# Another order for the small products of a state-space branch on TensorE

## What was changed

In all three functions the loop over the strips r becomes the innermost one, in `block_inputs` within the pairs (0, 2) and (1, 3) that were already there; r = 0 and 1 write to bank 4, r = 2 and 3 to bank 5. In `block_outputs` the four strips' products for the first output column range all stand ahead of those for the second.

```diff
                 for q in range(QUADS):
-                    for r in range(4):
-                        cols = slice(P * q + 32 * r, P * q + 32 * r + 32)
-                        for s in range(2):
+                    for s in range(2):
+                        for r in range(4):
+                            cols = slice(P * q + 32 * r, P * q + 32 * r + 32)
                             last = mm(ps[32 * r:32 * r + 32, 6, 32 * q:32 * q + 32], bb[:, 0, s, cols], c_t[:, s, cols],
                                       start=(s == 0), stop=(s == 1), skip_group_check=True)
...
-                for r in (0, 2, 1, 3):
-                    if r == 1:
+                for pair_ in ((0, 2), (1, 3)):
+                    if pair_[0]:
                         last.then_inc(bu_half, 1)
                         pe.wait_ge(bu_half, n + 1)
-                    rows = slice(32 * r, 32 * r + 32)
                     for s in range(2):
-                        c0 = T * (r % 2) + BLOCKS * s
                         for k, power in ((0, 1), (1, 0)):
-                            last = mm(ps[:, 4 + r // 2, c0:c0 + BLOCKS], b_pow[power][rows, s, q, :], u_v[rows, q, k, :],
-                                      start=(k == 0), stop=(k == 1), tile_position=(32 * r, 0), skip_group_check=True)
+                            for r in pair_:
+                                rows, c0 = slice(32 * r, 32 * r + 32), T * (r % 2) + BLOCKS * s
+                                last = mm(ps[:, 4 + r // 2, c0:c0 + BLOCKS], b_pow[power][rows, s, q, :], u_v[rows, q, k, :],
+                                          start=(k == 0), stop=(k == 1), tile_position=(32 * r, 0), skip_group_check=True)
...
-                for r in range(4):
-                    rows, cols = slice(32 * r, 32 * r + 32), slice(P * q + 32 * r, P * q + 32 * r + 32)
-                    for s in range(2):
+                for s in range(2):
+                    for r in range(4):
+                        rows, cols = slice(32 * r, 32 * r + 32), slice(P * q + 32 * r, P * q + 32 * r + 32)
                         mm(ps[rows, 6 + q // 2, c0 + 1:c0 + BLOCKS], c_t[:, 2 + s, cols], h[:, r, s, 0:BLOCKS - 1],
                            start=False, stop=(s == 1), skip_group_check=True)
-                    for s in range(2):
+                for s in range(2):
+                    for r in range(4):
+                        rows, cols = slice(32 * r, 32 * r + 32), slice(P * q + 32 * r, P * q + 32 * r + 32)
                         last = mm(ps[rows, 6 + q // 2, c0 + BLOCKS:c0 + T], c_t[:, s, cols], h[:, r, s, :],
                                   start=False, stop=(s == 1), skip_group_check=True)
```

## What the kernel has to compute

```python
def ssm_branch(u, ...):                     # u: (1, 256, 512)
    ug = u.reshape(1, 256, 32, 16)
    bu_re = einsum('bsgc,gpc->bsgp', ug, bb_re)
    bu_im = einsum('bsgc,gpc->bsgp', ug, bb_im)
    _, _, h_re, h_im = associative_scan(..., (a_re, a_im, bu_re, bu_im), axis=1)
    y = einsum('bsgp,gcp->bsgc', h_re, c_re) - einsum('bsgp,gcp->bsgc', h_im, c_im)
    y = gelu(y.reshape(1, 256, 512) + d * u)
    return y * sigmoid(y @ w_glu + b_glu)
```

## The kernel as it stood

| | before |
|---|---|
| median time of 3 runs | 1781.06 us |
| the profiled execution's own time | 1781.84 us |
| its span in the trace | 1780.0 us |
| mean granted clock of TensorE | 0.982 |
| TensorE matmul busy | 1724.8 us (97%), 9660 instructions |
| TensorE weight load busy | 1478.2 us (83%) |
| VectorE busy | 1471.1 us (83%) |
| ScalarE busy | 1093.1 us (61%) |
| chain that ended last, PE's share | 86% |
| block inputs, L1675 | 256 matmuls, median 270 ns each |
| block outputs, L1690 and L1693 | 128 and 128 matmuls, median 272 and 273 ns each |
| own block, L1647 | 128 matmuls, 196 ns each |

### One profiled run, no edit

How to read it: one execution, slowest core, us unless ns; L and a number is a source line. 1 busy time by engine, 2 the same in 40 slices (tenths; PEclk the granted TensorE clock), 3 DMA queues, 4 the chain that set the end, 5 groups by cost and what they waited for, 6 DMA issues and landing times.

```text
span 1780.0 us, 24645 instructions
## 1 busy us (share of the span) xinstructions
PE 1724.8 (97%) x9660; PEld 1478.2 (83%) x9660; DVE 1471.1 (83%) x1680; ACT 1093.1 (61%) x1153; POOL 161.4 (9%) x192
## 2 busy tenths in 40 slices
PE   8998999999999999889999999999999999999997
PEld 8977897999999989777888888888888888888785
DVE  7997856695568776569889989999898899899898
ACT  5422444443343354347777787777877777877775
POOL 1000001891004001000000000000000000000100
PEclk9988999999999999969999999999999999999999
DMA  9533543756554455349999999999999999999995
GB/s 329 163 110 101 184 166 117 256 167 200 187 167 120 145 183 192 112 143 362 374 382 359 367 379 374 358 377 373 372 362 375 380 358 366 380 376 357 386 372 218
DMA packets 171355, 491.72 MB, mean 276 GB/s; under 512 B 15088, under 2 KB 17152, under 8 KB 171104
## 3 DMA queue, kind: packets, MB, share of 16 engines
q1 hardware_dynamic: 165200, 468.25, 73.0%
q0 software_dynamic: 5616, 19.73, 3.1%
q10 hardware_dynamic: 416, 2.10, 0.3%
HBM read 484.25 MB, written 5.77 MB: 275 GB/s over the span
## 4 chain that ended last, share of the span: by engine, by line
PE 86%; DVE 5%; ACT 1%; issue 1%; DMA 1%; DVEq 0%; ACTq 0%
PE ps L1949 34%; PE ps L1954 17%; PE ps L1582 6%; PE ps L1583 6%; PE ps L1587 6%; PE ps L1600 3%; PE ps L1601 3%; PE ps L1605 3%; PE ps L1939 1%; PE ps L1675 1%; DVE w_lo L843 1%; PE ps L1811 1%; PE ps L1789 1%; DVE tiny L1066 1%; DMA raw<-in_moe_w 1%
## 5 line engine op out<-in xcount | busy, mean ns | idle before, releaser
L843 DVE TENSOR_TENSOR w_lo<-raw,w_hi 128x1024 fp32r<-128x1024 f32 x889 | 1085.4, 1250 | 235.2 <-ACT w_hi L579 142.9
L781 ACT ACTIVATE w_hi<-raw 128x1024 fp32r<-128x1024 f32 x672 | 701.2, 1060 | 151.1 <-PE ps L1954 141.6
L1949 PE MATMUL ps<-w_hi,xe 128*128 128x512 f32 x1792 | 495.8, 398 | 0.7 <-ACT w_hi L781 0.7
L1949 PEld LDWEIGHTS ps<-w_hi,xe 128*128 128x128 f32 x1792 | 334.7, 189 | 79.6 <-ACT w_hi L781 1.6
L579 ACT ACTIVATE w_hi<-raw 128x1024 fp32r<-128x1024 f32 x217 | 228.7, 1059 | 272.2 <-PE ps L1587 164.7
L1954 PE MATMUL ps<-w_lo,xe 128*128 128x512 f32 x896 | 282.7, 397 | 0.3 <-DVE w_lo L843 0.2
L1582 PE MATMUL ps<-xs,w_hi 128*128 128x256 f32 x1024 | 257.5, 288 | 12.2 <-ACT w_hi L579 8.0
L1583 PE MATMUL ps<-xs,w_hi 128*128 128x256 f32 x1024 | 254.6, 286 | 0.0
L1949 PE MATMUL ps<-w_hi,het 128*128 128x512 f32 x896 | 248.7, 399 | 0.0
L1582 PEld LDWEIGHTS ps<-xs,w_hi 128*128 128x128 f32 x1024 | 199.2, 195 | 14.9 <-DVE xs L860 6.9
L1954 PEld LDWEIGHTS ps<-w_lo,xe 128*128 128x128 f32 x896 | 168.4, 188 | 43.0 <-DVE w_lo L843 2.6
(11 more groups left out here) (388 smaller groups left out, 1654.6 us busy)
## 6 DMA issues: line engine op xcount, KB each, us to landing
raw<-in_moe_w SPq DMA_DIRECT2D x675, 512.0 KB, 5.4
raw<-in_ffn_w SPq DMA_DIRECT2D x66, 512.0 KB, 4.1
raw<-in_w_in SPq DMA_DIRECT2D x48, 512.0 KB, 4.2
raw<-in_xa_wv SPq DMA_DIRECT2D x16, 512.0 KB, 3.7
raw<-in_xa_wk SPq DMA_DIRECT2D x16, 512.0 KB, 3.8
raw<-in_w_out SPq DMA_DIRECT2D x16, 512.0 KB, 3.7
raw<-in_xa_wq SPq DMA_DIRECT2D x16, 512.0 KB, 4.3
raw<-in_xa_wo SPq DMA_DIRECT2D x16, 512.0 KB, 5.3
```

What stands on the lines that cost most here:

```text
L781: nc.scalar.activation(w_hi[:, m % SPLIT, :], raw[:, m % RAW, :], ACT.Copy).then_inc(hi_ready, 1)
L843: tt(w_lo[:, n % SPLIT, :], raw[:, n % RAW, :], w_hi[:, n % SPLIT, :].bitcast(F32), ALU.subtract).then_inc(lo_ready, 1)
L1949: mm(ps[:, banks + h_, :], x(k0 + i), wh[:, i, 512 * h_:512 * h_ + 512], start=(first_ and i == 0 and x is x_hi), stop=False, skip_group_c ...
```

## Timing with the edit

Faster: a run takes 1.2% less time than it did.

| | before | after |
|---|---|---|
| median time | 1782.06 us (4 runs, 1780.77 to 1783.85) | 1761.62 us (4 runs, 1760.54 to 1762.42) |
| span of the profiled execution | 1780.0 us | 1758.7 us |
| mean granted clock of TensorE | 0.982 | 0.986 |
| TensorE matmul busy | 1724.8 us | 1695.3 us |
| VectorE busy | 1471.1 us | 1471.3 us |

The ratio is 0.9882 with a 95% interval of 0.9869 to 0.9896: 20.4 us faster. The work is the same, 9660 matmuls in both.

The account below looks back on a forecast made before the run. TensorE was taken to bound layer 1 and VectorE to lead in layer 0. Savings of 8.9 us in layer 1 plus 4 in layer 0, 12.9, less about 1 for new waits, gave 12 us: 1769 us, range 1763 to 1776.

Parts of the forecast that it names:

- strips run side by side, two before and four after: Output blocks: about two strips run at once; four in turn take 1.0 to 1.1 us, 1.3 us less in each of eight.
- the input block: Input blocks, 3.40 us each: two strips instead of mostly one save some 0.4 us off each half, 0.85 us a block.
- The 64 tiny products: The tiny products of L1647 in the state-space stage: perhaps 0.3 us saved a layer.
- layer 1 keeps nearly all: Layer 1, TensorE busy 19.94 of 20 us: 8.9 us saved, nearly all of it kept.
- 1 us for new waits: Layer 1: about 1 us of the gain lost to new waits on VectorE.
- VectorE's scans set the pace there ... I count 4 us: Layer 0: of 8.9 us busy time, only blocks VectorE waits for and the last output block count, 4 us.
- more: Layer 0: busy time saved is 8.9 us, more at its lower clock; no size given for the extra.
- exposed weight loads: Both blocks: weight loads no longer hidden, each about 1.2 to 2.6 us longer, 1801 us; chance of slower 0.05.

## Review

### Why the gain was forecast too small

**Main cause of the measured outcome.** Matmuls that use other strips of the array run at the same time if their neighbours in the order let them, and TensorE's time was what set the end of most of these stages. An output block fell from 2.36 to 1.00 us and an input block from 3.40 to 2.32 us, 9.8 us a layer. When dense matmuls filled that time again (2.65 us ahead of each input block), 17.9 of the 20.4 us were gone. The smaller part is the granted clock of TensorE: it fell to 0.50 less often, for 22.1 us of busy time in layer 0 before and 7.0 after in the two profiled executions, and for 3.4 and 0.0 us in layer 1. New waits for VectorE took 7.4 us back in layer 0. Together the kernel became 20.4 us faster; 12 were forecast.

**Right: strips run side by side, two before and four after.** The forecast read this from the overlap of two matmuls of different strips and put the output block at 1.0 to 1.1 us; it measured 1.00. The Trainium skill, in "TensorE: Matmul & The Clock Gate", section "Part 3: Packing small matmuls", says that matmuls at different tile positions run concurrently in the array. This trace agrees, with 16 matmuls within 0.64 us. The same section of the Trainium skill has matmuls start strictly in order. This case's trace differs: in the kernel before, the ninth matmul of an output block, the first on the second strip, began at 110.13 us beside the fifth at 110.12 and ahead of the sixth to eighth; the measurement decides.

**Too small: the input block.** It was to save 0.85 us and saved 1.08. The 64 tiny products were to save 0.3 us a layer and saved 0.1 (0.79 to 0.69 us).

**Right in kind, too small in size: layer 1 keeps nearly all.** TensorE was busy for nearly all of that stage. The forecast had 8.9 us less 1 us for new waits, 7.9; 11.1 came. No new wait appeared (idle time of TensorE from 500 to 640 us: 1.9 us before, 1.7 after). Blocks, 4 x (1.08 + 1.36) + 0.1 = 9.9 us, and clock, 3.4 / 2 = 1.7 us, give 11.6. The same sum, with the block times and the low clock of each kernel, comes within 0.6 us of what layer 1 gained in all the others: 6.0 against 5.6 with only the input blocks reordered, 2.0 against 2.3 with only the output blocks reordered, 1.0 against 0.9 with dense matmuls ahead of each input block, 11.4 against 10.8 with four matmuls of a strip together in the output blocks, 8.6 against 8.3 with six together, and 4.4 against 4.1 with the input products computed twice.

**The step that failed: "VectorE's scans set the pace there ... I count 4 us" for layer 0.** Layer 0 gave 8.9 us. Two things were wrong in that count. First, more of the saved block time was kept than the blocks that VectorE waits for. The kernel that puts four matmuls of a strip together has nearly the blocks of the change (1.05 and 2.32 us) and nearly the low clock of the kernel before (18.5 us against 22.1), and layer 0 gave 6.5 us there. Its sum is 9.7 us of blocks and 1.8 of clock less 5.2 of new waits, 6.3. Second, the forecast named the low clock only as "more" and gave it no term. In the changed kernel the sum is blocks 9.9, clock (22.1 - 7.0) / 2 = 7.5 and waits -7.4 (idle time 13.9 to 21.3 us from 60 to 200 us), 10.0 against 8.9 measured; some blocks ran at the low clock before and are counted in both terms. The clock term is large, but a part of it turns into waits on VectorE: between these two kernels the low clock differs by 11.5 us, half of which is 5.8, and the gain by 2.4. So of the 4.9 us that were missing in layer 0, about 2.5 came at nearly the old low clock and about 2.4 with the clock, as far as two executions can tell. The window of 165 to 178 us that the forecast read, with TensorE busy for 7.13 of 13 us, lies at the end of the layer and holds its longest wait; other stretches had TensorE fully busy at a clock of 0.50.

**How much of the whole is clock.** Not the (22.1 - 7.0 + 3.4) / 2 = 9.3 us of the two profiled executions, since layer 0 gave waits back. Across 14 runs of the kernel before, the time falls by about 0.84 us for each 0.001 of mean clock (from 1784 us at 0.978 to 1780 at 0.983), across 9 others by 0.52; from 0.9804, the mean of the 14, to the 0.9845 of the changed kernel that is an estimate of 2 to 3.5 us. That the parts do not add up is no proof of it: with only the output blocks reordered the gain was 4.3 us, with only the input blocks 11.6, together 20.4, which is 4.5 more than the sum, but the intervals of the three gains are each over 2 us wide to either side. With the saved array time filled again by dense products the kernel took 1779.1 us, 2.5 below the kernel before, at a mean clock of 0.985.

**Fallen: exposed weight loads.** The other side, that with a strip changing at each product the weight loads come into the open (1801 us), did not happen: 16 matmuls with their loads pass in 0.64 us.

**Open.** In layer 1, 4 of 8 old input blocks (in two traces) were followed by a fall of the clock and none of 24 with two strips at work (in six traces), and length alone did not bring it back: blocks of 4.11 us stayed at full clock. The mean clocks of whole runs agree: they were 0.976 to 0.979 with only the output blocks reordered (7 runs), 0.978 to 0.983 in the kernel before (14), and 0.983 to 0.985 with only the input blocks reordered (4). That the order of the input block matters to the clock is shown by this; what exactly in the old block lowered it, and why it follows one such block and not the next, is not. In layer 0 the case is weaker. There all four old input blocks had a fall beside them in the kernel before, but only one of four where the output blocks alone were reordered. And near 121 us, where TensorE has just waited for VectorE, the clock also fell in three kernels with the new order, those with dense matmuls ahead of the input blocks, with four matmuls of a strip together in the output blocks and with the input products computed twice.

### What to carry to other kernels

Let products that use only some row or column strips of TensorE stand so that no strip gets more than about four matmuls in a row (two float32 products here). A block on four column strips took 1.00 us with two in a row and 1.05 with four, where runs of eight took 2.36; row strips were tried with runs of two and eight alone. Before a forecast, list the stretches of low granted clock in the stage and what TensorE did ahead of each: work there took nearly twice as long (1.86 us for an output block of 1.00), and a change that fills the array may remove some of it. On a stage with two bounding engines, start from TensorE's whole saving, block time and clock, and subtract an estimate of how its waits will grow (in layer 0 here 7.4 of 17.4 us, and 5.2 of 11.5 with four matmuls of a strip together), instead of counting only the blocks that the other engine waits for.

### What the runs showed of the hardware

- A column strip with 2, 4, 6 or 8 matmuls in a row gave an output block of 32 matmuls in 1.00, 1.05, 1.73 or 2.36 us. With four in a row the first matmul of the fourth strip, the thirteenth of the block, started within 0.05 us of the block's first, while with eight in a row the second strip started when the first began its fifth.
- TensorE can be shown as fully busy and still lose its clock: with only the output blocks reordered it was busy for 3.94 of the 4 us up to the end of an old input block (32 of 128 rows a matmul) and for 4.00 of the next 4, in which it was granted 0.57. With two row strips at a time this did not occur in layer 1 at all.
- 32-column products on four column strips were quick in either order: 64 of them took 0.79 us in runs of four and 0.69 us in runs of two.
